# One streaming-encoder step on one Trainium2 core: recurrence levels on all four array quarters, attention biases by DMA, norm sums between attention steps

### What does this kernel compute?

```python
# layer 0
q, k, v, pb = split(rmsnorm(x) @ w_in_e)        # 20 output tiles of 128 features
oa = attend(q, k, v, t5_bias, sink)             # band: own chunk of 64 and 2 before; 8 heads of 64
ob = rwkv7(pb)                                  # 8 heads; per chunk of 64 tokens a 64x64 recurrence
x += concat(oa, ob) @ w_out_e;  x += swiglu(rmsnorm(x))
# layer 1
q, k, v, pd = split(rmsnorm(x) @ w_in_o)
oc = attend(q, k, v, clipped_relative_bias)     # band: own chunk and 8 before
u = pd[..., :512] * sigmoid(pd[..., 512:])
z = depthwise_conv(u, 31 taps) + b              # 4 tiles of 128 channels
od = silu((z - mean(z)) * rsqrt(var(z) + eps) * g + b)   # mean and variance over 512 channels
x += concat(oc, od) @ w_out_o;  x += swiglu(rmsnorm(x));  y = rmsnorm(x)
```

### What was edited?

1. **Recurrence.** `level_left` and the first product of `level_right` now cross the partition halves: operands on half r, result on the other, so that X's transpose lives on the half opposite to X. The second product stays on its half. Y and the first product of head h go to bank 2h, the second to bank 2h+1. `intra` makes one more product per chunk and head (six instead of five), and the mask now cuts out the starting matrix, so that one DVE operation per head goes. `token_major` and the values product change banks, and buffers of `tm` are split.
2. **Bias by DMA.** `vec_sb` holds both vectors scaled; SP stores each head's vector 128 times in a row (`vec_rows`), 16 stores from one partition each, one behind each of weight tiles 2 to 17 of the first stage. Each head pair's biases are then loaded ready mirrored by one DMA. Mirror products, scaling copies and the wait of PE for the loads go; PE waits for the caches only ahead of block 8, DVE for the pair's bias, which it masks pair by pair (`masks`).
3. **Taps.** The rest of the taps runs two per step of attention C, behind `out`.
4. **Norm.** The sums are made in quarters of 272 tokens between steps 16 and 19 (mean) and 24 and 27 (variance); POOL squares between. One `sync_all` goes. The rest (Ln, Exp, scaling, SiLU) follows attention C at once. The reload of x starts at the barrier behind it.

```diff
+        TM_BANKS = (0, 2, 1)
...
             def intra(w, b):
-                bank = 0 if b % 2 == 0 else 2
+                bank = 2 if b % 2 == 0 else 0
...
                 for p, h in quads:
-                    last = pe.matmul(PS[halves[p], bank + h, 4 * CHUNK:5 * CHUNK],
-                                     at_rt[halves[h], 0, chunk(p)], bt_[halves[h], chunk(p)],
+                    pe.matmul(PS[halves[1 - p], bank + h, 4 * CHUNK:5 * CHUNK],
+                              at_rt[halves[h], 0, chunk(p)], bt_[halves[h], chunk(p)],
+                              start=True, stop=True)
+                for p, h in quads:
+                    last = pe.matmul(PS[halves[1 - p], bank + h, 5 * CHUNK:6 * CHUNK],
+                                     bt_[halves[h], chunk(p)], at_rt[halves[h], 0, chunk(p)],
                                      start=True, stop=True)
...
             def level_left(q, l):
...
-                        for r in halves:
-                            last = pe.matmul(PS[r, h, b * CHUNK:(b + 1) * CHUNK], bt_level[r, l, 3 * h + b, :],
-                                             xx[r, h, 0, b, :], start=True, stop=True)
+                        for r in range(2):
+                            swapped = halves[1 - r]
+                            last = pe.matmul(PS[halves[r], 2 * h, b * CHUNK:(b + 1) * CHUNK],
+                                             bt_level[swapped, l, 3 * h + b, :], xx[swapped, h, 0, b, :],
+                                             start=True, stop=True)
             def level_right(q, l):
...
                         if l < LEVELS - 2:
-                            for r in halves:
-                                pe.matmul(PS[r, 2 + h, b * CHUNK:(b + 1) * CHUNK], xx[r, h, 1, b, :],
-                                          y_sb[r, h, b, :], start=True, stop=True)
+                            for r in range(2):
+                                pe.matmul(PS[halves[1 - r], 2 * h, (WAVE + b) * CHUNK:(WAVE + b + 1) * CHUNK],
+                                          xx[halves[r], h, 1, b, :], y_sb[halves[r], h, b, :], start=True, stop=True)
                         for r in halves:
-                            last = pe.matmul(PS[r, 2 + h, (WAVE + b) * CHUNK:(WAVE + b + 1) * CHUNK],
+                            last = pe.matmul(PS[r, 2 * h + 1, (WAVE + b) * CHUNK:(WAVE + b + 1) * CHUNK],
                                              y_sb[r, h, b, :], xx[r, h, 1, b, :], start=True, stop=True)
...
-                                      PS[:, bank:bank + 2, 0:5 * CHUNK],
+                                      PS[:, bank:bank + 2, 0:6 * CHUNK],
...
-                        n = chain.step(dve.tensor_tensor(xx[:, h, 1, :, :], s[:, h, :, 0, :],
-                                                         x0_mask[:, :].unsqueeze(1).broadcast_to([P, WAVE, CHUNK]),
-                                                         ALU.mult))
                         dve.tensor_tensor(xx[:, h, 0, :, :], s[:, h, :, 4, :], eyes, ALU.add)
-                        chain.wait(n)
-                        dve.tensor_tensor(xx[:, h, 1, :, :], xx[:, h, 1, :, :], eyes, ALU.add)\
+                        dve.tensor_tensor(xx[:, h, 1, :, :], s[:, h, :, 0, :], eyes, ALU.add)\
...
         def att_pe(pe, cfg):
-            pe.wait_ge(sm["hk_loaded"], cfg["hk"] + 16 * 10)
-            for hd in range(8):
...
-                    last = pe.matmul(PS[:, 2 * (hd % 2) + c0 // 512, 0:cn], flip[:, :],
-                                     mem["hankel"][:, hd, c0:c0 + cn], start=True, stop=True)
...
+                if b == BLOCKS - 1 and m == 0:
+                    pe.wait_ge(sm["cache_loaded"], cfg["caches"])
+                if cfg["norm"]:
+                    norm_sums(n)
...
+            def norm_sums(n):
+                for src, first, done, ready in ((z_buf, MEAN_STEP, sm["lnm_done"], None),
+                                                (ln_t, VAR_STEP, sm["lnv_done"], sm["lnq_ready"])):
+                    g = n - first
...
+                    if g:
+                        pe.wait_ge(sm["lnc_ready"] if ready is None else sm["lnr_ready"], g)
+                    if g == 4:
+                        continue
+                    pe.wait_ge(se["max_ready"], 2 * n)
...
+                    for i in range(4):
+                        last = pe.matmul(PS[:, 1, P:P + QN], ones[:, :], src[:, i, g * QN:(g + 1) * QN],
+                                         start=i == 0, stop=i == 3)
+                    last.then_inc(done, 1)
...
         def att_dve(dve, cfg, taps=None):
-            if taps:
-                taps(len(TAP_LIST))
-            for hd in range(8):
...
+            def masks(m):
+                dve.wait_ge(bias_loaded[m], cfg["biases"])
+                two = mem["bias"][:, 2 * m:2 * m + 2, :]
+                dve.memset(two[0:HD, :, nb * P - CHUNK:nb * P], NEG)
+                ins = dve.memset(two[HD:P, :, 0:CHUNK], NEG)
...
+            def norm_read(n):
+                g = n - MEAN_STEP
+                if 0 <= g < 4:
+                    dve.wait_ge(sm["lnm_done"], g + 1)
+                    z = z_buf[:, :, g * QN:(g + 1) * QN]
+                    dve.scalar_tensor_tensor(z, PS[:, 1:2, P:P + QN].broadcast_to([P, 4, QN]), -1.0 / 512, z,
+                                             ALU.mult, ALU.add).then_inc(sm["lnc_ready"], 1)
...
+            def more_taps(n):
+                if cfg["norm"]:
+                    taps(3 if n == MEAN_STEP - 1 else 2)
...
-            each_step((stage_v, 0), (soft_scores, 0), (diagonal, 1), (out, VALUE_LAG))
+            each_step((stage_v, 0), (soft_scores, 0), (diagonal, 1), (out, VALUE_LAG), (more_taps, 0))
...
         def _(sp):
-            sp.dma_start(vec_home.ap().rearrange("a h c -> h a c"), vec_sb[0:8, :, :]).then_inc(sm["vec_stored"], 16)
-            sp_rest(sp, 0)
+            for i in range(2, 20):
+                sp_tile(sp, 0, i % 2, i)
+                if i < 18:
+                    which, hd = divmod(i - 2, 8)
+                    c0, cn = ((0, VEC_A), (VEC_A, VEC_C))[which]
+                    sp.dma_start(vec_rows[which].ap()[hd:hd + 1, :, :],
+                                 vec_sb[hd:hd + 1, c0:c0 + cn].unsqueeze(1).broadcast_to([1, P, cn]))\
+                      .then_inc(sm["vec_stored"], 16)
...
+                for m in range(PAIRS):
+                    src = bass.AP(tensor=vec_rows[which], offset=2 * m * P * length + P - 1,
+                                  ap=[[length - 1, P], [P * length, 2], [1, nb * P]])
+                    sp.dma_start(mem["bias"][:, 2 * m:2 * m + 2, 0:nb * P], src).then_inc(bias_loaded[m], 16)
...
             att_act(act, cfg_c)
-            sync_all("act", act)
             ln_act(act)
```

More of the change, by code:

```diff
@@ L1479, in soft_scores @@
                 first, end = cfg["soft_cols"](own, width)
+                if b == 0 and m == 0:
+                    masks(0)
+                if b == 0:
+                    dve.wait_ge(sm["mask_ready"], cfg["masks"] + m + 1)
+                if b == 4 and m + 1 < PAIRS:
+                    masks(m + 1)
                 dve.wait_ge(se["sc_done"], n + 1)
@@ L1547, in run, with ln_dve @@
                     state["last"] = chain.step(ins)
-            return run
-        QN = NT // 4
-        def quarters(t):
-            return t.rearrange("p (g c) -> p g c", g=4)
-        def ln_pe(pe):
-            for src, bank, done in ((z_buf, 0, sm["lnm_done"]), (ln_t, 4, sm["lnv_done"])):
-                for i in range(4):
-                    if bank:
-                        pe.wait_ge(sm["lnq_ready"], i + 1)
-                    for g in range(4):
-                        last = pe.matmul(PS[:, bank + g, 0:QN], ones[:, :], src[:, i, g * QN:(g + 1) * QN],
-                                         start=i == 0, stop=i == 3)
-                last.then_inc(done, 1)
-        def ln_dve(dve, chain):
-            dve.wait_ge(sm["lnm_done"], 1)
-            for i in range(4):
-                dve.scalar_tensor_tensor(quarters(z_buf[:, i, :]), PS[:, 0:4, 0:QN], -1.0 / 512,
-                                         quarters(z_buf[:, i, :]), ALU.mult, ALU.add).then_inc(sm["lnc_ready"], 1)
-            dve.wait_ge(sm["lnv_done"], 1)
-            dve.tensor_scalar(quarters(ln_r[:, :]), PS[:, 4:8, 0:QN], 1.0 / 512, LN_EPS, ALU.mult, ALU.add)\
-               .then_inc(sm["lnr_ready"], 1)
+                    if state["next"] == len(TAP_LIST):
+                        chain.wait(state["last"])
+                        dve.memset(up_t[:, 0, 0:1], 0.0).then_inc(sm["z_ready"], 1)
+            return run
+        def ln_dve(dve):
             dve.wait_ge(sm["lnz_ready"], 2)
@@ L1829, in _ @@
             dve.wait_ge(sm["consts_loaded"], N_CONST)
-            for n, (which, c0, cn) in enumerate(((0, 0, VEC_A), (1, 0, 512), (1, 512, VEC_C - 512))):
+            for n, (to, cn) in enumerate(((0, VEC_A), (VEC_A, 512), (VEC_A + 512, VEC_C - 512))):
                 dve.wait_ge(sm["vec_done"], n + 1)
```

(5 more changed lines are left out.)

143 lines of the change are left out of this document (70 added, 73 removed).

### Where does the old version spend its time?

The page is one execution under the profiler, slowest core; times in us unless marked ns, Lnnn a source line. Parts: engine busy times, 40 slices in busy tenths (PEclk is TensorE's granted clock), DMA queues, the critical chain, the costliest instruction groups (busy, mean ns, idle before and its releaser), DMA issues.

```text
span 3217.6 us, 58458 instructions
## 1 busy us (share of the span) xinstructions
PE 2894.4 (90%) x24095; PEld 2740.6 (85%) x24095; DVE 1269.3 (39%) x2462; ACT 741.8 (23%) x1359; POOL 822.4 (26%) x595
## 2 busy tenths in 40 slices
PE   4996759668798999999999999689789999999996
PEld 4996547547588999999999999657689999999996
DVE  5126655656552222111112499965322211111122
ACT  2001232332442312111122310045323121121211
POOL 3121000000025223223234622100353232222345
PEclk9998879779799999999999999889899999999998
DMA  3110000000021011111111211200211111111112
GB/s 116 46 46 30 2 2 3 2 2 3 19 83 40 33 53 46 40 46 42 48 41 42 99 53 39 85 19 2 82 39 33 53 46 40 46 42 49 46 38 70
DMA packets 51849, 133.95 MB, mean 42 GB/s; under 512 B 7128, under 2 KB 22104, under 8 KB 51432
## 3 DMA queue, kind: packets, MB, share of 16 engines
q1 hardware_dynamic: 51688, 131.61, 12.5%
HBM read 119.68 MB, written 11.92 MB: 41 GB/s over the span
## 4 chain that ended last, share of the span: by engine, by line
PE 70%; DVE 3%; ACT 0%; issue 0%; DMA 0%; SPq 0%; POOL 0%; DVEq 0%; POOLq 0%; ACTq 0%
PE PS L321 21%; PE PS L323 21%; PE PS L322 21%; PE PS L1382 3%; PE PS L1354 2%; PE PS L1408 2%; DVE zc L1541 1%; PE PS L1562 1%; PE PS L1330 0%; DVE h_lo L457 0%; PE PS L1368 0%; DVE x L1876 0%; DVE c_s L1485 0%; PE PS L352 0%; DVE h_lo L712 0%
## 5 line engine op out<-in xcount | busy, mean ns | idle before, releaser
L321 PE MATMUL PS<-h_hi,w_hi 128*128 128x384 f32 (+1 forms) x3456 | 1135.3, 329 | 67.7 <-POOL w_lo L413 26.8
L322 PE MATMUL PS<-h_lo,w_hi 128*128 128x384 f32 (+1 forms) x3456 | 1132.9, 328 | 0.0
L323 PE MATMUL PS<-h_hi,w_lo 128*128 128x384 f32 (+1 forms) x3456 | 1132.6, 328 | 0.0
L413 POOL TENSOR_TENSOR w_lo<-w_raw,w_hi 128x1024 fp32r<-128x1024 f32 (+2 forms) x208 | 470.1, 2261 | 1114.9 <-ACT w_hi L391 1114.9
L321 PEld LDWEIGHTS PS<-h_hi,w_hi 128*128 128x128 f32 x3456 | 652.7, 189 | 69.2 <-issue 68.9
L322 PEld LDWEIGHTS PS<-h_lo,w_hi 128*128 128x128 f32 x3456 | 652.9, 189 | 0.3
L323 PEld LDWEIGHTS PS<-h_hi,w_lo 128*128 128x128 f32 x3456 | 652.5, 189 | 0.0
L391 ACT ACTIVATE w_hi<-w_raw 128x1024 fp32r<-128x1024 f32 (+2 forms) x208 | 201.8, 971 | 916.7 <-PE PS L323 916.7
L684 DVE TENSOR_TENSOR x<-PS,x 128x384 f32 (+1 forms) x240 | 128.5, 536 | 557.2 <-PE PS L323 551.9
L323 PE MATMUL PS<-hid_hi,w_lo 128*128 128x384 f32 (+1 forms) x1056 | 346.9, 328 | 0.0
L321 PE MATMUL PS<-hid_hi,w_hi 128*128 128x384 f32 (+1 forms) x1056 | 346.7, 328 | 0.0
(11 more groups left out here) (259 smaller groups left out, 2876.7 us busy)
## 6 DMA issues: line engine op xcount, KB each, us to landing
w_raw<-in_w_gu SPq DMA_DIRECT2D x88, 512.0 KB, 3.5
w_raw<-in_w_d SPq DMA_DIRECT2D x48, 384.0 KB, 3.1
w_raw<-in_w_e SPq DMA_DIRECT2D x20, 512.0 KB, 3.5
w_raw<-in_w_o SPq DMA_DIRECT2D x20, 512.0 KB, 3.5
x<-in_x SPq DMA_DIRECT2D x4, 1536.0 KB, 9.1
x_home<-x SPq DMA_DIRECT2D x1, 4352.0 KB, 14.0
w_raw<-in_w_oe SPq DMA_DIRECT2D x8, 512.0 KB, 3.5
w_raw<-in_w_d SPq DMA_DIRECT2D x16, 256.0 KB, 2.7
```

The lines of the kernel that those rows point to most:

```text
L321: pe.matmul(out, w_h, a_h, start=k == 0, stop=False)
L322: pe.matmul(out, w_h, a_l, start=False, stop=False)
L323: last = pe.matmul(out, w_l, a_h, start=False, stop=k == kn - 1)
L413: pool.tensor_tensor(w_lo[slot][:, 0:kn, :], w_raw[slot][:, 0:kn, :], w_hi[slot][:, 0:kn, :].bitcast(F32), ALU.subtract).then_inc(sm["w_lo ...
```

### How fast was the old version?

| | us |
|---|---|
| median of 3 runs | 3216.78 (3213.02 to 3218.01) |
| the profiled execution's own time | 3219.74 |
| its span, first to last instruction | 3217.6 |
| 20 weight tiles of layer 0, one each | 11.84 |
| attention A: first load to first `soft_scores` | 826.92 to 843.40 |
| attention C: taps after the barrier | 2077.22 to 2101.4 |
| attention C: bias set-up | 2102.25 to 2113.6 |
| attention C: 36 steps | 2113.6 to 2258.9 |
| norm, up to the next stage's first instruction | 2259.03 to 2292.13 |

### What was expected?

Weight-tile matmuls on PE, two thirds of the chain, were left unchanged; gains lay where PE is not full. Terms summed to -57.3, +18.7 for stores made -38.6: 3181.1, or 3178 at the median, range 3150 to 3200 us.

### Faster or slower?

New time over old: 0.9823, so faster.

| us | before | after |
|---|---|---|
| median (runs) | 3217.4 (4) | 3160.15 (4), 3155.14 to 3163.16 |
| ratio, 95% interval | | 0.9823 [0.9806, 0.984] |
| profiled execution: time, span, mean granted TensorE clock (share of full speed) | 3219.74, 3217.6, 0.946 | 3155.14, 3153.3, 0.955 |

The gain is 57 us median to median and 64.6 between the two profiled executions; 39 was forecast. 3160 lies inside the range, but it is the time of the first rival.

A forecast was written before the change was run, and what follows sets the result against it.

The forecast's parts named there:

- first rival: First stage: the stores hide, one partition feeding them at 51 GB/s; total 3159.5 us; chance 0.22.
- the term of the stores: First stage: C stores between weight tiles make loads 35.3 us late, 16.6 to spare, so PE loses 18.7 us.
- fourth rival: First stage: stores below 19.8 GB/s choke the weight loads, slower than before, 3710 us at 6.4 GB/s; chance 0.05.
- Levels: Recurrence: crossing and straight right products overlap, 0.35 us less per level, 19.6 us gained in all; bounds 0 and 19.6.
- Start of a wave: Recurrence: one DVE operation fewer against extra products and wider masked copies; 0, within 3 us either way over 12 waves.
- second rival: Recurrence: crossing and straight products don't overlap, so the 19.6 us go; total 3198 us; chance 0.10.
- Attention C: Start and taps: first `soft_scores` at 2081.8 instead of 2113.87, DVE then bound by taps in steps 0 to 8; 20.6 us gained.
- Ln: Norm behind attention C: ACT's Ln starts when its last copy ends, 2256.52 instead of 2280.94; 24.4 us gained.
- Norm sums: Attention C: eight steps each take four products of 272 columns on a full PE, 1.90 us a quarter; 15.2 us lost.
- attention A: First `soft_scores` at 830.7 instead of 843.40, 12.7 us earlier, 3.8 and 1.0 given back; net 7.9, bounds 5 and 12.7.
- The term for colder steps: Attention A: an estimated 10 us more of steps run at 3.8 us each instead of some 2.4; 3.8 us lost.
- third rival: Attention C, steps 0 to 8: DVE-bound, so PE's clock stays at the lower level; total 3208 us; chance 0.08.

The follow-up runs named there:

- c_stores_160_rows: The kernel after with each of the eight C stores a quarter longer, 160 rows instead of 128, the extra rows unused: 3185.0 us, ratio 0.9902.
- c_stores_twice: The kernel after with each of the eight C stores issued twice, the second into an unused copy: 3274.2 us, ratio 1.0174.
- banks_only: The kernel before with the level edits alone, same banks and instruction count, but no product crossing the partition halves: 3220.2 us, ratio 1.0001.
- levels_alone: The kernel before with the level edits of the recurrence only, crossing included: 3199.0 us, ratio 0.995.
- squares_on_dve: The kernel after with the norm's squares on DVE, behind `out`, instead of on POOL: 3159.3 us, ratio 0.9821.
- stores_8_partitions: The kernel after with each of the 16 broadcast stores reading eight partitions instead of one, same bytes: 3160.55 us, ratio 0.9824.

### Why was the prediction right or wrong?

**Wrong: the term of the stores, +18.7, measured 0.** The forecast of the total lay in its range with this term wrong. Without it the sum was -57.3, and the medians moved by 57.3; that the two agree so closely is luck, for the other parts missed by up to 4.3 us, in both directions. The term counts a C store at 15.0 us, 26 GB/s from one partition, a rate that no row of the kernel before shows. The runs showed 14.4 us in its place, 27.3 GB/s, and with eight partitions the lateness vanishes; what sets the rate of one partition no run shows. The rate was close, but two sizes built on it were wrong.
- *The period.* "A C store and a load take 16.25": I added the load's 1.25 us, and took 15.0 for the store where it is 14.4. c_stores_160_rows and c_stores_twice show the period of the stores' bytes alone; the load goes beside them. So the loads come 8 x 2.56 = 20.5 us late instead of 35.3. This is 14.8 of the 18.7: with my slack it would have left 3.9 us, and ACT was indeed 4.1 late.
- *The slack.* I followed a tile to ACT (16.6 us) and took ACT's lateness for PE's. But PE takes the tile only when it is done with the one before, a period after ACT's start. ACT takes a tile at 89.39 (113.07 less two periods) and POOL is done with it at 92.94, so 11.84 - 3.55 = 8.3 us more are to spare, 24.9 together. c_stores_160_rows shows 24.7 of them used up before PE is late.

The first rival's time came true, not its reason: the C stores went at 27.3 GB/s, not at 51. The fourth rival needed a rate below 19.8 GB/s.

**Right in mechanism, with their sizes.** *Levels*: the overlap gave 18.0 for 19.6 by one pair of executions, 14 at the least. Levels without state work gave 0.31 each, where 0.35 was counted. Where `outside` stands on PE, the step behind it takes 2.64 to 3.34 us, 2.88 on average, instead of 3.21 or a little more: 0.35 gained, not the 0.70 that counted head 1 too. *Start of a wave*: 2.7 lost, inside its 3. The second rival is refuted by banks_only against levels_alone, 21 us apart. *Attention C*: the start came 0.5 us and the taps 2.2 us better than forecast; DVE was the bound as said. *Ln*: 24.4, to the decimal. *Norm sums*: 16.2 for eight quarters (15.2 forecast); the step behind the last mean costs 1.4 more, the masks that stand ahead of a narrow step's `soft_scores` 0.9, and steps 8 and 9 are 1.4 shorter.

**Right in place, wrong in price: attention A.** The start gave 11.4 of its 12.7: SP issued the first bias load 5.35 us behind the last vector operation of the recurrence (803.09 to 808.44), where the kernel before needed 3.87. The term for colder steps (+3.8) did not come:

```profile
812.63 1.23 PE L1356 MATMUL PS<-akvq 64*128 64x256 f32 x4 [3.60 <-DVE a_stat L1506]
815.08 1.23 PE L1356 MATMUL PS<-akvq 64*128 64x256 f32 x4
817.93 0.70 PE L1356 MATMUL PS<-akvq 64*128 64x256 f32 x4
```

The trace before shows two levels of the granted clock there, 0.50 (826 to 840) and 1.00 (851 to 900). I counted 10 us more of steps at the lower one, an estimate that no run bears out; there were none. The 36 steps took 74.5 us (75.4 before; 73.2 to 75.7 over all executions here, so the 0.8 says little). The first group at 0.70 comes 5.9 us behind the first `soft_scores` (812.07 to 817.93), in the kernel before 7.2 (843.40 to 850.56). There the granted clock had risen to 0.74 in the mirror products (837 to 843) and was back at 0.50 in the steps at 847 to 850, so the steps began at the lower level there too, mirror products or not. The third rival fails as well: in C the granted clock was 0.81 over steps 0 to 8 (2048.0 to 2086.2), and 1.00 from there to the end of the steps.

What is left between -64.4 and the 57 of the medians is the two profiled executions themselves; in the one after the recurrence was a short one.

### What carries over to other kernels?

Here a store that was held by its single partition and a load of all partitions beside it cost the longer of the two, the store's 14.4 us, not their sum. Count slack to the engine that bounds, through every buffer on the way, not to the first engine that shows a wait. And an engine with slack on average is still the bound where its work is bunched: thinner taps, none ahead of the barrier, most of the sums taken off PE and the squares off POOL won another 20 us beside the change's 57.

### What did the runs show of the hardware?

- **A POOL operation held DVE up.** A `tensor_scalar` pair of 0.48 us (2142.62 in squares_on_dve) took 2.25 (2139.07 in the kernel after) when a POOL operation of 2.00 us on SBUF started beside it; it ended 0.3 behind POOL. POOL started 0.02 ahead (2139.05), and at most 0.2 of DVE's 0.48 can have run beside it. In the three steps before, the pair took 2.19 to 2.31 us and ended 0.2 to 0.3 behind POOL.
- **SP itself was held by slow stores.** In the kernel after its issue of a store took up to 14.03 us (224.39), where it took 0.34 in stores_8_partitions (210.13). The load that SP issued next started only then (238.46).
- **Quarters of the array overlapped by kind, not by bank.** In levels_alone straight and crossing products of the same operands alternate 0.01 to 0.04 us apart and take 0.06 for four instructions (481.24 to 481.30); in banks_only two straight ones in separate banks take 0.12 for four and follow one another (487.43 to 487.55).
